# Casting the convolved rows on ScalarE instead of GpSimd in a bidirectional RG-LRU

## The edit

ScalarE evicts every `cv` unit a second time, as bf16 with the bias added, straight into `LUB`; it does so ahead of VectorE's fp32 eviction of the same bank, which waits for it. The casts of POOL are gone. The semaphore `l_ub` now counts tiles of 512 (8 per head) instead of quarters (4 per head).

```diff
@@ pe_l, gate_step
-            q.wait_ge("l_ub", 4 * h + conv_order(h).index(hf) + 1)
+            q.wait_ge("l_ub", 8 * h + 2 * conv_order(h).index(hf) + 2)
@@ act_l
+        def cast(head, k, u):
+            ti = cv_tile(head, k)
+            q.wait_ge("l_unit", u + 1)
+            if head > 0:
+                q.wait_ge("l_gmm", 4 * (8 * (head - 1) + 4 + k // 2) + 4)
+            e.activation(out=LUB[:, ti * TW:(ti + 1) * TW], in_=ps[4 + u % 4][:], func=AF.Identity, bias=lcb[:, head:head + 1]).then_inc(*inc("l_ub"))
+
+        for kind, head, k, u in unit_list[-1]:
+            cast(head, k, u)
         for w in range(32):
             units = unit_list[w]
             tanh_step(4 * w)
             tanh_step(4 * w + 1)
             decay(2 * w)
             for kind, head, k, u in units[:SPLIT[0]]:
-                if kind in ("gf", "gr"):
+                if kind == "cv":
+                    cast(head, k, u)
+                elif kind in ("gf", "gr"):
                     gate(kind, head, k, u)
             tanh_step(4 * w + 2)
             for kind, head, k, u in units[SPLIT[0]:SPLIT[1]]:
-                if kind in ("gf", "gr"):
+                if kind == "cv":
+                    cast(head, k, u)
+                elif kind in ("gf", "gr"):
                     gate(kind, head, k, u)
             tanh_step(4 * w + 3)
             decay(2 * w + 1)
             for kind, head, k, u in units[SPLIT[1]:]:
-                if kind in ("gf", "gr"):
+                if kind == "cv":
+                    cast(head, k, u)
+                elif kind in ("gf", "gr"):
                     gate(kind, head, k, u)
             root(2 * w)
             root(2 * w + 1)
@@ dve_l, keep
             ti = cv_tile(head, k)
+            q.wait_ge("l_ub", 8 * head + k + 1)
             if head > 0:
                 q.wait_ge("l_bu", 8 * (head - 1) + 4 + k // 2 + 1)
-                q.wait_ge("l_ub", 4 * head)
@@ pool_l
-        def cast(h, pos):
-            hf = conv_order(h)[pos]
-            evicted(q, "cv", h, 2 * pos + 1)
-            if h > 0:
-                q.wait_ge("l_gmm", 4 * (8 * (h - 1) + 4 + pos) + 4)
-            e.tensor_copy(out=LUB[:, hf * TH:(hf + 1) * TH], in_=LU[:, hf * TH:(hf + 1) * TH]).then_inc(*inc("l_ub"))
...
         diag(0)
-        cast(0, 0)
-        cast(0, 1)
         for w in range(33):
             h, p = w // 4, w % 4
             if p == 0:
-                for pos in (2, 3):
-                    if h < 8:
-                        cast(h, pos)
-                    if h > 0:
-                        product(h - 1, pos)
+                if h > 0:
+                    product(h - 1, 2)
+                    product(h - 1, 3)
             if p == 1 and h + 1 < 8:
                 diag(h + 1)
             if p == 3:
-                for pos in (0, 1):
-                    if h + 1 < 8:
-                        cast(h + 1, pos)
-                    product(h, pos)
+                product(h, 0)
+                product(h, 1)
```

## What the kernel has to compute

```python
z_f, z_x, z_y, z_g = split_in(h_lat @ w_in)
u = dwconv1d(z_x, conv_w, conv_b)                 # width 4, per channel, plus bias
for each direction:
    r = sigmoid(u @ ga_w + ga_b)                  # per head, 128 x 128
    i = sigmoid(u @ gx_w + gx_b)
    log_a = -8 * r * softplus(-lam)
    a = exp(log_a)
    b = sqrt(max(-expm1(2 * log_a), 1e-12)) * (i * u)
    h = linear_scan(a, b, h0)                     # h[t] = a[t] * h[t-1] + b[t]
r = (h_fwd + h_bwd) * gelu(z_y)
```

## The kernel as it stood

| | value |
|---|---|
| measured time, median of 3 | 2920.8 us (2918.3 to 2921.58) |
| profiled execution | 2922.07 us, span of its slowest core 2920.2 us |
| granted TensorE clock, all cores | 0.923 to 0.926 |
| recurrence stage in the trace | about 515 to 1170 us |
| busy in 515 to 1170 us | PE 565.6, DVE 540.2, ACT 501.2, POOL 172.2 us |

### Its profile

The page is one execution under the profiler, slowest core; times in us unless marked ns, Lnnn a source line. Parts: engine busy times, 40 slices in busy tenths (PEclk is TensorE's granted clock), DMA queues, the critical chain, the costliest instruction groups (busy, mean ns, idle before and its releaser), DMA issues. The chain is left out here.

```text
span 2920.2 us, 37444 instructions; the slowest of 8 cores (2874.2 to 2920.2 us)
## 1 busy us (share of the span) xinstructions
PE 2385.9 (82%) x11764; PEld 1120.6 (38%) x11764; DVE 1376.5 (47%) x1779; ACT 1138.4 (39%) x1939; POOL 698.7 (24%) x557
## 2 busy tenths in 40 slices
PE   3426734988888887399986999999898999999896
PEld 0215613333333333145543444444343444444343
DVE  0136615588888888477771222222233222222134
ACT  0156617677777778034451222222111222222111
POOL 1001100133322222122233223332123233223122
PEclk8557968999999999699997999999999999999898
DMA  9908992996644312688863333333794333333585
GB/s 153 169 0 170 184 206 66 173 132 120 115 104 100 84 69 80 213 277 267 256 208 90 87 102 104 94 102 88 231 299 152 87 106 92 101 92 102 181 248 163
DMA packets 294997, 413.79 MB, mean 142 GB/s; under 512 B 71155, under 2 KB 212339, under 8 KB 294676
## 3 DMA queue, kind: packets, MB, share of 16 engines
q1 hardware_dynamic: 213862, 307.23, 36.7%
q0 software_dynamic: 79840, 101.02, 19.2%
q10 hardware_dynamic: 1104, 3.15, 0.3%
HBM read 291.55 MB, written 124.39 MB: 142 GB/s over the span
## 5 line engine op out<-in xcount | busy, mean ns | idle before, releaser
L1511 PE MATMUL ps<-H,rgn 128*128 128x512 bf16 (+1 forms) x3520 | 653.6, 346 | 65.7 <-ACT U L1575 28.2
L1676 POOL TENSOR_TENSOR DG<-I,FCQ 128x2048 bf16<-128x2048 bf16 x88 | 316.5, 3617 | 668.7 <-PE ps L1528 661.3
L1511 PEld LDWEIGHTS ps<-H,rgn 128*128 128x128 bf16 x3520 | 301.4, 99 | 427.4 <-issue 100.8
L1616 DVE CAST U<-ps 128x512 bf16<-128x512 f32 (+1 forms) x220 | 126.1, 597 | 557.2 <-PE ps L1511 302.5
L1575 ACT ACTIVATE U<-ps 128x512 bf16<-128x512 f32 (+1 forms) x220 | 109.7, 524 | 590.1 <-PE ps L1511 297.6
L1528 PE MATMUL ps<-UT,DG 128*128 128x512 bf16 x1408 | 324.9, 389 | 13.7 <-DMA UT<-U 13.4
L1657 DVE SCALAR_TENSOR_TENSOR P<-ps,FBQ,GTG 128x512 bf16<-128x512 f32 x176 | 132.1, 751 | 222.0 <-PE ps L1528 212.1
L1528 PEld LDWEIGHTS ps<-UT,DG 128*128 128x128 bf16 x1408 | 134.1, 98 | 184.2 <-issue 21.1
L1603 ACT ACTIVATE GTG<-ps,FBQ 128x512 f32<-128x512 f32 x176 | 120.8, 687 | 193.0 <-DVE P L1657 138.8
L1549 PE MATMUL ps<-rgn,PB 128*128 128x512 bf16 x704 | 158.2, 387 | 8.4 <-DMA rgn<-wd_s 8.4
L1549 PE MATMUL ps<-wdh,PB 128*128 128x512 bf16 x704 | 153.9, 379 | 0.0
(11 more groups left out here) (177 smaller groups left out, 3520.0 us busy)
## 6 DMA issues: line engine op xcount, KB each, us to landing
UT<-U SPq DMA_DIRECT2D x704, 70.1 KB, 2.1
gate_s<-GR SPq DMA_DIRECT2D x128, 256.0 KB, 3.7
GG<-gate_s SPq DMA_DIRECT2D x64, 512.0 KB, 5.7
rgn<-wu_s SPq DMA_DIRECT2D x44, 512.0 KB, 4.3
PB<-P SPq DMA_DIRECT2D x704, 32.0 KB, 1.8
rgn<-wd_s SPq DMA_DIRECT2D x40, 512.0 KB, 6.3
wdh<-wd_s SPq DMA_DIRECT2D x40, 512.0 KB, 6.6
XA<-x SPq DMA_DIRECT2D x8, 2048.0 KB, 16.5
```

The lines of the kernel that those rows point to most:

```text
L1511: ins = e.matmul(o, lhsT=w[:, kc, (c % 2) * 128:(c % 2) * 128 + 128], rhs=rhs, start=kc == 0, stop=kc == 7)
L1616: return e.tensor_copy(out=dst, in_=src)
L1676: e.tensor_tensor(out=DG[d % 3][:], in0=I32[:].unsqueeze(1).broadcast_to([128, 64, 32]), in1=FCQ[:, 2 * (s % 22) + wi, :].unsqueeze(2).bro ...
```

## Timing with the edit

Slower: a run takes 1.6% more time than it did.

The change makes the kernel slower: the ratio to the kernel before is 1.016 (95% interval 1.0133 to 1.0187). So the forecast had the right sign, but its 2932 us and its range to 2946 us were too low.

The account below looks back on a forecast made before the run. TensorE, VectorE and ScalarE were taken to bind each other in the recurrence stage. 1.9 us per head gave 15 us over eight, lowered to 11 us for the start's 2 us and slack: 2932 us, range 2913 to 2946.

Parts of the forecast that it names:

- the right sign: Whole kernel: the change makes it slower, chance 0.60, against 0.22 for faster and 0.18 for within 0.2%.
- The step that failed: Recurrence stage: TensorE never waited for POOL's 32 casts, so removing their own time was worth nothing.
- the 2 us: Start of the stage: some 2 us won, since the first gate products wait for a faster cast.
- the two early places of a head: Twice per head VectorE evicts before ScalarE finishes its decay; following ScalarE's copies makes its square 1.8 and 1.4 us late.
- the 1.9 us: Net loss per head in the recurrence stage: 1.8 + 1.4 - 1.3 us, making 15 us over eight heads.
- The gain from contention: VectorE additions beside POOL's casts get back about 0.8 us per cast; 1.3 us per head counts on the path.
- The 0.5 us: Worth of a second of a head's four casts to VectorE's path, beside one at full worth, about 0.8 us.
- The allowance for slack: Recurrence stage: part of the 15 us delay may vanish in other slack; with the start's gain, 11 us was taken.
- The rival of the forecast: Most of 0.8 us x 32 is on VectorE's path, existing waits absorb the delays: about 2902 us; faster, chance 0.22.

## Looking back

### Why the direction was right and the size wrong

**The main cause of the slowdown.** The casts on POOL did a second job that their busy time does not show: they stood ahead of the weight conversions (DMAs from fp32 to bf16, which POOL issues) in POOL's program, and the fourth of them waited for the last convolved tile of the first head. With the casts gone, POOL issues six conversions from 510.8 instead of 531.7 us on, beside the stores of `Y` (a result of the stage before). On that core the DMA moved 111 GB/s instead of 276 in the ten microseconds after 510. The four stores took 21.9 us to issue instead of 6.9, the weights `WLX` behind them came late, and TensorE stood still for them for 20.8 to 25.6 us, by core. ScalarE waited 32.0 to 36.0 us for a store of the gates, which stands further back in the same queue, and that wait ended last. With one wait added to the changed kernel, which holds the conversions until that last tile is evicted, it took 2936.4 instead of 2966 us (1.0076 instead of 1.016 times the kernel before). And the kernel before, with nothing changed but those six conversions moved to the front, took 2942.5 instead of 2918.9 us. This part is 26 us at the start of the stage, more than half of the 46.5 us that the traces show in all. Why the conversions make the rest of the DMA so slow stays open.

**The step that failed.** The forecast said that TensorE had never waited for POOL's casts, so that their own time was worth nothing, and that the start of the stage would win 2 us from a faster cast. The first half is true of the profile: no wait of TensorE was put down to a cast. The conclusion does not follow: an instruction also holds back everything behind it in its engine's program. The profile before had this to show. The view of the tile `LUB` puts 375.3 us of idle time, in 30 waits for VectorE's eviction, in front of the casts:

```profile
DVE LU L937: 375.3, 30
```

And the timeline of POOL has the first conversion, at 531.73 us, right behind the fourth cast, which had waited 8.46 us. The forecast did not look at what POOL would do in place of waiting, and so it had no term for the conversions. The start lost 26 us where it was to win 2. Nor did the 2 us show once the conversions were held: the start then took 68.4 us, against 68.0 us before.

The forecast foresaw only the smaller part of the loss. With the conversions held, the changed kernel took 2936.4 us, near the forecast 2932 us and well inside the forecast range; that the larger, unforeseen part had the same sign was luck.

**Per head, the mechanism was right.** The forecast had VectorE's square begin 1.8 and 1.4 us late at the two early places of a head, because its evictions must now follow ScalarE's copy, which stands behind the decay. One head of each kernel (core 4 before, core 2 after), cut at the same four instructions of VectorE:

| stretch of a head, us | before | after | difference |
|---|---|---|---|
| drive after the late pair of window 0 to the square after the early pair of window 3 | 44.72 | 46.49 | +1.77 |
| to the square after the early pair of window 0 | 21.66 | 23.19 | +1.53 |
| to the square after the late pair of window 0 | 11.22 | 10.44 | -0.78 |
| to the drive | 4.77 | 4.77 | 0.00 |
| sum | 82.37 | 84.89 | +2.52 |

(Each row is the difference of two starts in the timelines, for instance 836.70 - 791.98 = 44.72 before, and 788.71 - 742.22 = 46.49 after; the other starts are 754.33, 775.99, 787.21 and 791.98 before, 788.71, 811.90, 822.34 and 827.11 after.) With only the order at the bank put right for the early pairs, and ScalarE still making all 64 copies, the time fell from 2936.4 to 2912.8 us. So waiting in that order is the cause of this part, and ScalarE's 40 us of added work is not. (That the two places agree to 0.03 and 0.13 us is in part chance: the forecast took 0.57 us for a copy, which took 0.67 us, and heads of one core differ by more than that.) The forecast counted the 1.9 us for eight heads. In the part of the stage behind the first gelu eviction there are only seven such pairs of places, since no head follows the last one: 7 x 2.5 = 17.6 us, beside 18.6 us measured.

**The gain from contention was one term too large.** The forecast gave VectorE back 0.8 us on the path and 0.5 us more at a second place, 1.3 us per head. The 0.8 us came: the addition of the two directions, three of four times beside a cast, fell from a mean of 1741 ns over 29 instances to 1214 ns, 15.3 us in all, and the third row of the table shows 0.78 us of it. The 0.5 us is found nowhere in the table. At the last place of the head, from the start of the drive to the scan behind it, VectorE took 4.26 us after and 4.40 us before. The drive itself took 2.11 us, against 1.79 us before and 1.22 us elsewhere in the head, though POOL's product of the results had ended before it began (kernel after, core 2):

```profile
824.84 2.14 POOL L1045 TENSOR_TENSOR GTL<-GTL,LH 128x1024 bf16<-128x1024 bf16 x1 [7.38 <-DVE LH L1007]
826.91 1.41 POOL L1052 DMA_DIRECT2D wd_s<-w_down  x2
...
827.11 2.11 DVE L964 SCALAR_TENSOR_TENSOR LI<-LI,LR 128x1024 f32<-128x1024 f32 x1 [2.42 <-ACT LR L887]
```

What ran beside it was POOL's issue of two conversions and then, from 828.35 us, its work on the weights of the next convolutions; which of them made the drive longer was not tried. The missing 0.5 us is most of the gap between the forecast 1.9 us per head and the measured 2.5 us. The Trainium skill ("SBUF — State Buffer", section "SBUF: two separate sides") states that a GpSimd instruction that reads SBUF and a VectorE instruction with two SBUF inputs exclude each other for a whole instruction. The trace agrees: additions with two SBUF inputs were 0.8 us longer beside the casts, and are not without them; and the casts themselves took 1.83 us where they began during a square of VectorE, and 1.04 us where VectorE was idle.

**The allowance for slack was not there.** The sum of the forecast was 15 us, lowered by 2 us for the start and by another 2 us for slack. The rest of the stage, behind the first gelu eviction, lost 18.6 us, and with the conversions held 16.8 us: next to the 17.6 us that the table gives for seven heads, slack absorbed little or nothing of it.

**Why not faster.** The rival of the forecast had 0.8 us for each of 32 casts come back to VectorE's path. VectorE's additions got back 15.3 us of busy time and not 25.6, and in the head above only 0.78 us of three such gains shows. What is left is small: with the conversions held and VectorE first at the early pairs, the rest of the stage took 588.4 us instead of 595.1 us, and the whole kernel 0.9988 of the time before, with an interval that holds 1.

### What to carry to other kernels

Before taking instructions off an engine, read what comes behind them in its program, above all the DMA that it issues: a wait in front of a bulk transfer may be what keeps the DMA engines free for others, and then, where the instruction goes, an explicit wait has to stay; here it was worth some 25 us. When two engines must read the same bank one after the other, try the order in which the one that the cycle waits for goes first and the other copies from what the first one wrote; here that was worth 23.6 us. Compute the cost of a new order from the timeline, at each place where the waiting engine used to be early; here the two places came out at 1.77 and 1.53 us, forecast as 1.8 and 1.4.

### What was not expected of the hardware

Six transfers of 512 KB each, issued 21 us earlier, cut what the DMA moved from 276 to 111 GB/s and from 284 to 185 GB/s in the two stretches of ten microseconds that follow, though the DMA engines stayed as busy (shares of 0.93 and 1.11 before, 0.84 and 1.28 after). These are the numbers of one core; on all eight the conversions began at 505 to 514 us of the core's own span, and the four stores took 15.3 to 21.9 us to issue instead of 6.7 to 7.1. What in these conversions, which read fp32 and write bf16, makes the traffic beside them so slow was not tried, nor whether the other cores' conversions have a part in it.
